# Cross-attention memory products moved from the latent attention stage into the first expert loop

## The edit

Three things change. First, eight quarter tiles of the memory values and two key tiles become ten units of eight 256-column products each, one behind each of the turns 4 to 13 of the first expert loop (the PE and ScalarE code of all sixteen turns is written out for that). Their weights, 5 MB, are loaded between slabs 20 and 22 of the loop into rooms which early slabs have left; the results are stored ahead of slab 93 from X's room and another. Second, the latent attention has eight slabs instead of eleven, and its products are in a new order: the two head groups are interleaved, and the first group's half of the output projection runs between the softmax steps of the second. Third, at the end of a loop, the last expert's hidden tile, PSUM bank and output tile are separate, so its down product comes directly behind that of its neighbour.

```diff
-MLA_SLABS = ("dkv", "q_down", "xk1", "uk_uv", "q_up0", "q_up1", "xv0", "xv1", "wo0", "wo1", "xk2")
+MLA_SLABS = ("dkv", "q_down", "uk_uv", "q_up0", "q_up1", "wo0", "wo1", "xk2")
+MEMORY_UNITS, MEMORY_TURN, MEMORY_LOADS, MEMORY_STORES = 10, 4, 21, 93
+def expert_steps_written_out(step, behind):
+    for t in range(EXPERTS // BODY):
+        for b in range(BODY):
+            step((t, b), t == EXPERTS // BODY - 1 and b == BODY - 1)
+        behind(t)
 # SyncE
+                def memory_loads():          # behind slab MEMORY_LOADS
+                    sp.wait_ge(s["slabs_done"], n0 + 2 * RING + 2)
+                    for half, dsts in enumerate(mem_w_v):
...
+                            sp.dma_start(dst.rearrange(...), w[...]).then_inc(s["mem_loaded"], 16)
+                    sp.dma_start(mem_w_k, wkv[:, 384:640].rearrange(...)).then_inc(s["mem_loaded"], 16)
+                def memory_stores():         # ahead of slab MEMORY_STORES
+                    sp.wait_ge(s["xkv_out"], 2 + MEMORY_UNITS)
+                    sp.dma_start(vx_park, X[:, :, :]).then_inc(s["xkv_stored1"], 16)
+                    sp.dma_start(kx_park[:, 3:5, :], xk_two).then_inc(s["xkv_stored1"], 16)
...
+                if layer == 0:
+                    sp.wait_ge(s["xkv_stored1"], 16 * 2)
                 fetch_x()
 # PE
+            def memory_unit(u):
+                if u == 0:
+                    pe.wait_ge(s["mem_loaded"], 16 * 5)
+                pe.wait_ge(s["xkv_out"], 2 + u)
+                for k in range(KD):
...
+                    mm = pe.matmul(PS[:, 2, T:2 * T], *operands, start=(k == 0), stop=(k == KD - 1), ...)
+                mm.then_inc(s["xkv_mm"], 1)
...
+                            if own_room(e):                    # step(): the last expert
+                                down(e, w, last)
+                                combine(before(e), 0)
+                                continue
...
+                            if own_room(next_expert(e)):
+                                turn_hid(next_expert(e), 0)
                             down(e, w, last)
 # PE, mla()
                 turn(X)
-                mem_keys(MLA0 + 2, hmT, (0,), 3, 0).then_inc(s["xkv_mm"], 1)
+                keep_busy(3, 8)
...
-                mem_keys(MLA0 + 2, hmT, (1,), 7, T).then_inc(s["slabs_done"], 1)
...
-                mem_values(0, 5)
...
-                mem_values(5, 8)
...
-                attend(0, MLA_BATCHES, scores, values, between(8), between(12))
-                keep_busy(7, 4)
+                queries_rope(0); queries_nope(0); turn_rope(0); queries_rope(1)
+                scores(0); scores(1)
+                queries_nope(1); turn_rope(1)
+                turn_weights(0); scores(2); values(0); turn_weights(1); scores(3); values(1)
+                out_products(0, 0, own)
+                turn_weights(2)
+                out_products(0, 1, own)
+                values(2); turn_weights(3)
+                out_products(1, 0, own)
+                values(3)
+                out_products(1, 1, own)
...                                          # then the second group's half, out_products(half, t, other)
```

More of the change, by code:

```diff
@@ L171 @@
 PEELED = 2
+MEMORY_UNITS = 10
+MEMORY_TURN = 4
+MEMORY_LOADS = 21
+MEMORY_STORES = 93
 def place_of(n):
@@ L239, in before, with is_last @@
     return e[0], e[1] - 1
+def is_last(e):
+    return isinstance(e[0], int) and linear(e, 1, 0) == EXPERTS - 1
 def is_first(e):
@@ L657, in experts @@
                         placed(j)
+                    if layer == 0 and j == MEMORY_LOADS:
+                        memory_loads()
                 turns = EXPERT_SLABS // RING
@@ L665, in experts @@
                 for j in range((turns - 1) * RING, EXPERT_SLABS):
+                    if layer == 0 and j == MEMORY_STORES:
+                        memory_stores()
                     placed(j)
+                if layer == 0:
+                    sp.wait_ge(s["xkv_stored1"], 16 * 2)
                 fetch_x()
@@ L673, in _ @@
             rows(MLA0 + 1, a["wq_down"][0], KD, Q_RANK)
[L674 to L677, removed]
+            rows(MLA0 + 2, a["w_uk"], KKV, HEADS * NOPE)
+            sp.dma_start(slab(MLA0 + 2)[:, 2048:].rearrange("p (k w) -> p k w", k=KKV),
+                         a["w_uv"].rearrange("(k p) w -> p k w", p=P)).then_inc(loaded(MLA0 + 2), 16)
             for hb in range(2):
                 w = HB * (NOPE + ROPE)
-                rows(MLA0 + 4 + hb, a["wq_up"][0][:, hb * w:(hb + 1) * w], KQ, w)
-            for half in range(2):
-                rows(MLA0 + 6 + half, wkv[:, D + half * 512:D + (half + 1) * 512], KD, 512)
+                rows(MLA0 + 3 + hb, a["wq_up"][0][:, hb * w:(hb + 1) * w], KQ, w)
             loads_ahead()
             for half in range(2):
-                rows(MLA0 + 8 + half, a["wo"][0][:, half * 512:(half + 1) * 512], HEADS, 512)
-            rows(MLA0 + 10, wkv[:, 640:1024], KD, 384)
+                rows(MLA0 + 5 + half, a["wo"][0][:, half * 512:(half + 1) * 512], HEADS, 512)
+            rows(MLA0 + 7, wkv[:, 640:1024], KD, 384)
             experts(1, MOE1)
@@ L799, in mem_keys @@
                 return mm
[L801 to L814, removed]
+            def memory_unit(u):
[3 more added lines that the diff above has]
+                for k in range(KD):
+                    if u < KD:
+                        half, tile, cols = u // 4, u // 2 % 2, slice(u % 2 * T, (u % 2 + 1) * T)
+                        parts = mem_w_v[half]
+                        each = KD // len(parts)
+                        w = parts[k // each].rearrange("p (k w) -> p k w", w=512)[:, k % each, cols]
+                        operands = hmT[:, k, tile * P:(tile + 1) * P], w
+                    else:
+                        operands = mem_w_k[:, k, (u - KD) * P:(u - KD + 1) * P], hmT[:, k, :]
+                    mm = pe.matmul(PS[:, 2, T:2 * T], *operands, start=(k == 0), stop=(k == KD - 1), skip_group_check=True)
+                mm.then_inc(s["xkv_mm"], 1)
             def keep_busy(bank, n):
@@ L965, in gate_up, with own_room @@
                             beside(linear(e, windows, w))
+                    def own_room(e):
+                        return windows == 1 and is_last(e)
                     def turn_hid(e, w):
@@ L971, in turn_hid @@
                         wait(pe, g["hidT"], linear(e, windows, w))
+                        if layer == 0 and windows == 1 and isinstance(e[0], int) and e[1] == 0 and MEMORY_TURN < e[0] <= MEMORY_TURN + MEMORY_UNITS:
+                            pe.wait_ge(s["xkv_out"], 2 + e[0] - MEMORY_TURN)
                         for c in range(KF // HALVES):
@@ L985, in combine @@
                                 rows = slice(half * WINDOW, (half + 1) * WINDOW)
-                                mm = pe.matmul(PS[:, 4 + 2 * t + half, :], buf[rows, t * P:(t + 1) * P], y2[rows, :],
+                                mm = pe.matmul(PS[:, 4 + 2 * t + half, :], buf[rows, t * P:(t + 1) * P], (y2_last if own_room(e) else y2)[rows, :],
                                                start=first, stop=last, skip_group_check=True)
@@ L1025, in experts, with unit_behind, units_ahead_of_last @@
                             turn_hid((0, 0), w - 1)
-                    expert_steps(pe, step)
+                    def unit_behind(turn):
+                        if MEMORY_TURN <= turn < MEMORY_TURN + MEMORY_UNITS:
+                            memory_unit(turn - MEMORY_TURN)
+                    def units_ahead_of_last():
+                        pe.wait_ge(g["hidT"], (EXPERTS - BODY) * windows + windows - 1)
+                        for u in range(MEMORY_UNITS):
+                            memory_unit(u)
+                        pe.wait_ge(s["xkv_out"], 2 + MEMORY_UNITS)
+                    if layer == 0 and windows == 1:
+                        expert_steps_written_out(step, unit_behind)
+                    elif layer == 0:
+                        expert_steps(pe, step, units_ahead_of_last)
+                    else:
+                        expert_steps(pe, step)
                     if layer:
@@ L1057, in _ @@
             moe(0, "ffn0", MOE0)
[L1059 to L1083, removed]
             def mla():
@@ L1114, in mla, with keys_up @@
                 mm.then_inc(s["lat_turned"], 1)
+                pe.wait_ge(s["lat_T"], 1)
+                slab_wait(MLA0 + 2)
+                uk = slab(MLA0 + 2)[:, 0:2048].rearrange("p (k n) -> p k n", k=KKV)
+                uv = slab(MLA0 + 2)[:, 2048:].rearrange("p (k n) -> p k n", k=KKV)
+                def keys_up(heads):
+                    for h in heads:
+                        for k in range(KKV):
+                            mm = pe.matmul(PS[:, h // 2, h % 2 * T:(h % 2 + 1) * T], uk[:, k, h * NOPE:(h + 1) * NOPE], cT[:, k, :],
+                                           start=(k == 0), stop=(k == KKV - 1))
+                        if h % 2:
+                            mm.then_inc(s["kv_mm"], 1)
```

(183 more changed lines are left out.)

179 lines of the change are left out of this document (61 added, 118 removed).

## What the kernel has to compute

```python
# first block
x = x + pool_mixer(rms_norm(x), ...)
x = x + hier_moe(rms_norm(x), ...)             # layer 0: 32 experts, top 2
k_nope, k_rope, v = shared_kv(x, ...)          # latent c_kv 256 wide, then w_uk, w_uv
x = x + mla_attention(rms_norm(x), ...)        # wq_down, wq_up, 8 heads, wo
x = x + hier_moe(rms_norm(x), ...)             # layer 1
x = rms_norm(x)
# second block
x = x + mix(rms_norm(x))                       # S5, mLSTM, gates
k, v = split(rms_norm(mem_2) @ x_wkv_2)        # 1024 x 2048: keys, values of the memory
x = x + cross_attn(rms_norm(x), k, v)
x = x + conv_ffn(rms_norm(x))

def expert(xr, e):
    return (silu(xr @ w_gate[e]) * (xr @ w_up[e])) @ w_down[e]   # 1024x512, 1024x512, 512x1024
```

## Where the time went without the edit

| | before |
|---|---|
| median of three runs | 1687.35 us (1687.29 to 1689.33) |
| profiled execution, its own time | 1685.24 us |
| span of the profile | 1683.5 us |
| PE busy | 1598.2 us (95%) |
| VectorE / ScalarE / GpSimd busy | 456.9 / 234.3 / 96.7 us |
| HBM read / written | 506.38 / 5.24 MB, 304 GB/s over the span |
| granted PE clock | 0.998 |
| stretch of the first expert loop | about 40 to 508 us |
| stretch of the latent attention | about 508 to 658 us |
| routing and second expert loop | about 658 to 1144 us |

### Profiler output for the unedited kernel

How to read it: one execution, slowest core, us unless ns; L and a number is a source line. 1 busy time by engine, 2 the same in 40 slices (tenths; PEclk the granted TensorE clock), 3 DMA queues, 4 the chain that set the end, 5 groups by cost and what they waited for, 6 DMA issues and landing times.

```text
span 1683.5 us, 21965 instructions
## 1 busy us (share of the span) xinstructions
PE 1598.2 (95%) x9007; PEld 994.0 (59%) x9007; DVE 456.9 (27%) x985; ACT 234.3 (14%) x519; POOL 96.7 (6%) x165
## 2 busy tenths in 40 slices
PE   7999998898989999999998888989999999999998
PEld 7755544444445765755544444447568857788843
DVE  4311111111112332312211111114986411344411
ACT  4110000000002131101000000003122212200000
POOL 2300000000000000009400000000000000000000
PEclk9999999999999999999999999999999999999999
DMA  9999999999998734799999999999332453444400
GB/s 319 417 424 424 426 426 426 426 426 426 427 424 301 246 122 177 292 405 423 428 426 427 425 426 426 427 423 364 117 117 100 150 200 100 163 150 150 150 25 25
DMA packets 107943, 512.46 MB, mean 304 GB/s; under 512 B 17034, under 2 KB 46315, under 8 KB 74091
## 3 DMA queue, kind: packets, MB, share of 16 engines
q1 hardware_dynamic: 105595, 506.24, 75.0%
q10 hardware_dynamic: 2288, 5.40, 0.9%
HBM read 506.38 MB, written 5.24 MB: 304 GB/s over the span
## 4 chain that ended last, share of the span: by engine, by line
PE 62%; DMA 31%; DVE 4%; SPq 1%; issue 1%; ACT 0%; POOL 0%; DVEq 0%; ACTq 0%; POOLq 0%
DMA ring<-in_w_up 30%; PE PS L957 14%; PE PS L1514 9%; PE PS L1001 5%; PE PS L1225 5%; PE PS L1526 4%; PE PS L986 3%; PE PS L900 2%; PE PS L1433 2%; PE PS L1204 2%; PE PS L812 2%; PE PS L1475 2%; PE PS L1408 2%; PE PS L797 1%; PE PS L1417 1%; DMA ring<-in_x_wkv 1%
## 5 line engine op out<-in xcount | busy, mean ns | idle before, releaser
L957 PE MATMUL PS<-ring,arena 128*64 128x256 f32 x3968 | 449.2, 381 | 55.6 <-DMA ring<-in_w_up 43.6
L957 PEld LDWEIGHTS PS<-ring,arena 128*64 128x64 f32 x3968 | 287.6, 137 | 237.5 <-DMA ring<-in_w_up 60.9
L1001 PE MATMUL PS<-ring,arena 128*64 128x512 f32 x992 | 226.5, 598 | 1.2 <-ACT arena L1693 1.2
L2170 DVE TENSOR_TENSOR arena<-PS,arena 128x256 f32<-128x256 f32 x64 | 27.2, 425 | 720.5 <-ACT arena L1685 720.5
L1001 PEld LDWEIGHTS PS<-ring,arena 128*64 128x64 f32 x992 | 66.2, 136 | 152.9 <-issue 152.9
L1514 PE MATMUL PS<-hT,ring 128*128 128x256 f32 x640 | 138.3, 379 | 0.0
L1514 PEld LDWEIGHTS PS<-hT,ring 128*128 128x128 f32 x640 | 121.6, 190 | 16.5
L986 PE MATMUL PS<-arena,hT 64*128 64x512 f32 x512 | 127.2, 615 | 1.2 <-ACT arena L1702 1.2
L1693 ACT ACTIVATE arena<-PS 128x256 f32<-128x256 f32 x64 | 24.6, 384 | 508.4 <-PE PS L973 508.4
L1225 PE MATMUL PS<-hT,ring 128*128 128x256 f32 x384 | 85.8, 384 | 0.0
L1702 ACT ACTIVATE arena<-PS 128x512 f32<-128x512 f32 x64 | 38.2, 597 | 306.2 <-PE PS L1001 306.2
(11 more groups left out here) (434 smaller groups left out, 1417.3 us busy)
## 6 DMA issues: line engine op xcount, KB each, us to landing
ring<-in_w_gate SPq DMA_DIRECT2D x62, 2048.0 KB, 25.5
ring<-in_w_up SPq DMA_DIRECT2D x62, 2048.0 KB, 25.6
ring<-in_w_down SPq DMA_DIRECT2D x62, 2048.0 KB, 24.6
ring<-in_f_w_up SPq DMA_DIRECT2D x22, 1024.0 KB, 6.6
ring<-in_w_in SPq DMA_DIRECT2D x9, 2048.0 KB, 18.8
ring<-in_f_w_down SPq DMA_DIRECT2D x5, 2048.0 KB, 8.0
arena<-in_w_gate SPq DMA_DIRECT2D x2, 2048.0 KB, 23.9
ring<-in_x_wkv SPq DMA_DIRECT2D x2, 2048.0 KB, 8.4
```

Of the source, the lines that this page charges most:

```text
L957: mm = pe.matmul(PS[half * WINDOW:(half + 1) * WINDOW, bank, m * half_f:(m + 1) * half_f], xw[bank][:, k, :], mat(k, F_EXP)[:, half * half ...
L1001: mm = pe.matmul(PS[half * WINDOW:(half + 1) * WINDOW, 3, :], hidT[:, w, k * WINDOW:(k + 1) * WINDOW], mat(k, D)[:, half * 512:(half + 1) ...
```

## Forecast, written ahead of the run

The prediction took the first expert loop as bound by weight transfers and the latent attention by PE. Attention -31, loop 1 +17 and loop ends -3 us summed to -17 us: predicted 1671 us, range 1662 to 1680.

## Timing with the edit

The kernel now needs 1.1% less time.

| | before | changed |
|---|---|---|
| median | 1687.32 us (1685.17 to 1689.33, 4 runs) | 1667.49 us (1665.62 to 1674.3, 4 runs) |
| ratio | | 0.9892, 95% interval 0.9879 to 0.9906 |
| profiled execution, its own time | 1685.24 us | 1674.3 us |
| span | 1683.5 us | 1672.5 us |

The kernel is 1.1% faster, 19.8 us by the medians. The profiled execution of the changed kernel is the longest of its four, so its span shows only 11.0 us of that.

What follows compares the result with a forecast made beforehand.

Steps and rivals of the forecast that it cites:

- The loop pays for bytes, not for PE work: First expert loop: 5.24 MB of memory weights and 1.31 MB of stores add 15.4 us at 426 GB/s, all on the path.
- A turn of the loop with a unit leaves PE 0.9 us behind: First expert loop: 3.4 us per unit against 2.6 us idle; 9 us behind in all, 1 to 2 us on the path.
- The term for the whole loop: First expert loop: added transfers and PE falling behind together make it longer by 17 us.
- The stores cost 3 us: First expert loop: 1.31 MB of stores, counted at 426 GB/s within the 15.4 us of added transfers, all on the path.
- The attention gives 31 us: Latent attention: 36 us of PE work removed, about 1 us of filler added, 3 to 4 us of waits exposed; about 31 us gained.
- The order is needed, not decoration: Latent attention: second group's queries and half the output products cover waits the values covered, leaving 3 to 4 us exposed.
- The loop ends give 3 us: Ends of both expert loops: last down product beside its neighbours hides the copies between them, 1.5 us per loop, 3 us for two.

Runs made afterwards that it cites:

- second profile: The changed kernel run and profiled once more with no edit, against the kernel before on the same chip: 1669.4 us, ratio 0.9893, span 1667.8 us.

## Afterwards

### Why the prediction was right, and where its sizes were off

The forecast was 1671 us (1662 to 1680), and 1667.49 us came out, against 1687.32 us before. **The main cause of the gain:** memory products left a stage whose length PE's work sets and went into an expert loop whose length the weight transfers set, where PE had idle time for them. The attention stage with the loop's end before it became 37.4 us shorter (159.83 to 122.44 us), loop 1 became 18.9 us longer (440.06 to 458.96 us), the rest stayed at 1025 to 1026 us. With seven eighths of the moved products left out, the kernel took 1669.98 us, where the changed kernel took 1669.4 us: in the loop they are free.

- *The loop pays for bytes, not for PE work: 15.4 us for 6.55 MB.* Right in kind. Without the loads of the 5.24 MB the kernel took 1654.67 us, 14.7 us less, and loop 1 alone was 13.5 us shorter. The forecast had them in at 12.3 us, by the loop's usual 426 GB/s; these weights come in short packets, which moved at 388 GB/s with the engines full. The Trainium skill, page "DMA: Bandwidth & Descriptors", section Specifications, puts the smallest transfer for line rate at 512 B; here packets of 1 to 2 KB stayed about 9% below what the expert slabs reach, so the measurement decides.
- *A turn of the loop with a unit leaves PE 0.9 us behind, and 1 to 2 us of that reach the path.* This step was wrong. (Its own figures, 3.4 us of unit less 2.6 us of idle time, give 0.8 us.) A turn with a unit kept PE busy for 29.5 us, as long as its transfers take, and at the loop's end PE was not behind but waited 4.2 us for the last up slab. The term for the whole loop was 17 us and measured 18.9 us. The loads alone account for 13.5 us and the stores for 2.6 us of that; no single run accounts for the other 2.8 us. By the bytes of the stretch, 15.5 us are the added 6.57 MB at 425 GB/s, and 3.4 us the fall of the mean rate to 422 GB/s, of which the short packets are about 1.2 us.
- *The stores cost 3 us.* About right as transfers, but that is not all they cost. With only 64 KB of the 1.31 MB stored, loop 1 was 2.6 us shorter, PE's wait before the last up group fell from 4.22 to 1.29 us, and that group took 3.67 instead of 6.10 us. Behind the long wait the granted clock was 0.53 between 520 and 525 us, which is mostly the lower of the two levels, 1.2 GHz of 2.4. The sum had no term for these 2.4 us. The Trainium skill, "TensorE: Matmul & The Clock Gate", section HAM oscillation, tells of kernels in which waits for DMA send the clock down; the trace agrees, with 0.53 behind this wait.
- *The attention gives 31 us, with 3 to 4 us of waits left exposed.* Too low. In the new order the wait between its steps was 0.4 us in all, since the second group's queries and half of the output products stand where the values stood. And the old order had waits of its own (1.3 us for the key weights, 1.3, 1.1 and 0.9 us for VectorE and ScalarE) that left with it. The added filler products took 1.95 us, where the forecast had 1. Where the clock stayed full, with the stores cut, the stage from the last up group on was 39.7 us shorter than before.
- *The order is needed, not decoration.* The prediction counted on the fillers without pricing them. Two runs did: in the kernel before, cutting the value products to an eighth in their old places took some 25 us of work out and gave 9.6 us; and with the changed kernel's output products all put last, it took 1675.93 us, 6.5 us more, with 5 us of new waits and a clock of 0.58 in 10 us. So 6.5 us of the gain by the medians (9.3 us in the stage itself) hang on where the output products stand. What the interleaving of the two head groups is worth by itself, no run shows.
- *The loop ends give 3 us.* Too high. From the last up group to the last combine, loop 1 took 18.56 us before and 17.25 us where the clock was full, 1.3 us less. At loop 2 it was 19.67 us before, 19.36 us in the second profile of the changed kernel and 19.83 us with the stores cut, so no sure gain. The waits between those groups had been only 0.3 to 0.7 us each. This is read from the traces; no run undid it alone.

Stage by stage the forecast had -31, +17 and -3 us. The second profile has -37.4 us (with 1.3 us of loop end in it), +18.9 us, +0.6 us for the rest and +2.2 us for a later start, in all -15.7 us of span; by the medians the gain was 19.8 us at first and 17.1 us beside that profile. The main mechanism was right. That the total came so close is in part luck: the attention gave about 5 us more than forecast, and loop 1, the second loop end and the start took about 6 us away.

### What to carry to other kernels

Work whose inputs are ready early belongs in the stage where its engine idles, but its transfers should not go there if that stage is the one that DMA fills: here the products were free and their 5.24 MB cost 13.5 us plus the stores. No run tried to load them elsewhere; without the loads the kernel took 14.7 us less, and that bounds what it could give. Taking filler out of a chain of dependent steps gives only part of its time (9.6 of 25 us) unless other independent work takes the same places. A wait of some microseconds on PE should be priced with the slower products behind it: 4.2 us of wait brought another 2.4 us.

### What the runs showed that I had not expected

The clock before the first loop. In both profiles of the changed kernel the granted clock was 0.82 to 0.84 between 30 and 50 us and the first expert product came at 61.24 and 60.79 us; in the profile before and in the five others it came at 58.02 to 59.10 us, though four of those have the same code up to there. It is about 2 us, and the cause of the lower clock stays open. The delay went on into the loads: the gate slab issued at 99.96 us in the profile before was issued at 102.20 us in the second profile of the changed kernel, and between 100 and 110 us the DMA engines moved 334 GB/s where they had moved 418. Open too is the fall to 0.66 between 650 and 655 us in the changed kernel, where PE was busy throughout.

Transfers can fill the engines and still differ by a tenth: full engines moved 388 GB/s of short packets and 425 GB/s of expert slabs.
